# Attention scores of the second mixer, computed from rounded halves of queries and keys

### Which function is being tuned?

```python
def mixer_c(xn, w_in, ...):
    proj = xn @ w_in
    q = proj[..., :C_MIX].reshape(b, s, G, R, Dh)
    ...
    k_c, v_c, k_s, v_s, k_w, v_w = kvs
```

### Which lines change?

Keys are kept once for each set (`c_k`, in the rows of `squares`), without zeros; ScalarE rounds them to `c_k_high`, GpSimd subtracts to get `c_k_low`. Both halves of the 128 rows hold the same 64 dimensions of a key. The scaled queries (in the rows of `branch_out`, four tiles in turn) are rounded by ScalarE and their rest is taken by GpSimd; a head's rounded queries take 64 rows of `c_q_parts`, their rest the other 64. One product with `c_k_high` thus gives rounded and rest of the queries at once, and a second one with `c_k_low` adds to it. Each unit has four fp32r products in place of two fp32 products. The compressed scores stay in fp32.

```diff
@@ ScalarE @@
+        for g in range(2):
+            act.wait_ge(*sig.emptied("c_k", g))
+            act.copy(t.c_k_high[:, g], t.c_k[:, g]).then_inc(s.c_k_rounded, 1)
+        def query_high(m):
+            act.wait_ge(*sig.emptied("c_q", m))
+            for odd in range(2):
+                rows = slice(64 * odd, 64 * odd + 64)
+                act.copy(t.c_q_parts[rows, (2 * m + odd) % (2 * Q_TILES), :], t.c_qT[rows, m % Q_TILES, :]).then_inc(s.c_q_rounded, 1)
+        query_high(0)
...
+            if i % 4 == 1 and i <= 25:
+                query_high(i // 4 + 1)
@@ TensorE, causal_units @@
-            pe.matmul(b[:, 0:P], q[:, 0:P], k[:, 0:P], start=True, stop=True)
-            pe.matmul(b[:, P:3 * P], q[:, P:2 * P], k, start=True, stop=True).then_inc(s.unit_scored, 1)
+            for n, part in enumerate(k):
+                matmul(b[:, 0:P], q[:, 0:P], part[:, 0:P], n == 0, n == len(k) - 1)
+            for n, part in enumerate(k):
+                ins = matmul(b[:, P:3 * P], q[:, P:2 * P], part, n == 0, n == len(k) - 1)
+            ins.then_inc(s.unit_scored, 1)
@@ TensorE, mixer_c @@
+            if u == 0:
+                pe.wait_ge(s.c_k_split, 2)
+            if u % 2 == 0:
+                pe.wait_ge(s.c_q_split, u // 2 + 1)
...
-        causal_units(C_FIRST, C_UNITS, lambda u: t.c_qT[:, u // 4, :], lambda u: t.c_kz[:, u % 2, (u // 2) % 2, u // 2 // NSA_R, :],
+        causal_units(C_FIRST, C_UNITS, lambda u: t.c_q_parts[:, u // 2 % (2 * Q_TILES), :],
+                     lambda u: [part[:, u % 2, u // 2 // NSA_R, :] for part in (t.c_k_high, t.c_k_low)],
@@ GpSimd @@
-    for place in (t.c_kcz, t.c_kz, t.c_vcb, t.c_hv4, t.c_pc):
+    for place in (t.c_kcz, t.c_vcb, t.c_hv4, t.c_pc):
         pool.memset(place[:], 0.0).then_inc(s.c_zeroed, 1)
+    for g in range(2):
+        pool.wait_ge(s.c_k_rounded, g + 1)
+        pool.tensor_tensor(t.c_k_low[:, g], t.c_k[:, g], t.c_k_high[:, g].bitcast(F32), ALU.subtract).then_inc(s.c_k_split, 1)
+    pool.wait_ge(s.c_k_split, 2)
+    for m in range(KD):
+        for odd in range(2):
+            rows, others = slice(64 * odd, 64 * odd + 64), slice(64 - 64 * odd, P - 64 * odd)
+            high = t.c_q_parts[rows, (2 * m + odd) % (2 * Q_TILES), :]
+            pool.wait_ge(s.c_q_rounded, 2 * m + odd + 1)
+            if 2 * m + odd > 0:
+                pool.wait_ge(s.c_q_split, 2 * m + odd)
+            pool.tensor_tensor(t.c_q_parts[others, (2 * m + odd) % (2 * Q_TILES), :], t.c_qT[rows, m % Q_TILES, :], high.bitcast(F32), ALU.subtract).then_inc(s.c_q_split, 1)
```

More of the change, by code:

```diff
@@ L464 @@
     "a_padded a_zeroed a_convolved a_conv_scaled a_k_roped a_k_spread_act a_k_spread_dve a_q_roped "
-    "c_zeroed c_blocks c_gates_turned c_gelu_in c_gelu_out c_hid_out c_projected c_cmp_scored c_cmp_topped c_cmp_exped "
+    "c_zeroed c_k_rounded c_k_split c_q_rounded c_q_split c_blocks c_gates_turned c_gelu_in c_gelu_out c_hid_out c_projected c_cmp_scored c_cmp_topped c_cmp_exped "
     "c_cmp_weighted c_cmp_turned c_cmp_copied "
@@ L512, in __init__ @@
         self.mT = sb("branch_out", [P, KD, TT])
+        self.c_k = self.sq[:, :, X1].rearrange("p (i g) n -> p i g n", i=2)
+        self.c_qT = self.mT[:, 3:3 + Q_TILES, X1]
         self.cols = sb("norm_columns", [P, 8])
@@ L551, in __init__ @@
                 self.c_vcb = sb("c_vc", [P, NSA_G, NSA_R, DH], own)
-                self.c_kz = sb("c_k", [P, 2, 2, NSA_G, SEQ], own)
+                self.c_k_high = sb("c_k_high", [P, 2, NSA_G, SEQ], own, F32R)
+                self.c_k_low = sb("c_k_low", [P, 2, NSA_G, SEQ], own, F32R)
+                self.c_q_parts = sb("c_q_parts", [P, 2 * Q_TILES, SEQ], own, F32R)
                 self.c_val = sb("c_v", [P, 2, 2 * NSA_G * DH], own)
                 self.c_gates = sb("c_gates", [P, 2, 3 * NSA_H], own)
-                self.c_qT = sb("c_q", [P, KD, SEQ], own)
                 self.c_cs = sb("c_cmp_raw", [P, NSA_G, 2, NSA_R, N_CMP], own)
@@ L677 @@
 CMP_UNIT, CMP_COLS, CMP_N = 2, 3 * P, 2 * NSA_R * N_CMP
+Q_TILES = 4
 C_OUT_AT = {25: 0, 26: 1, 27: 2, 28: 3, 29: 4, 30: 5, 33: 6}
@@ L1619, in mixer_c @@
                 dve.tensor_tensor(t.c_blk[64 * half:64 * half + 64, j], src, place, ALU.add).then_inc(s.c_blocks, 1)
-        dve.wait_ge(s.c_zeroed, 5)
+        dve.wait_ge(s.c_zeroed, 4)
         for g in range(2):
@@ L1624, in mixer_c @@
                 rows = slice(64 * odd, 64 * odd + 64)
-                to = [t.c_kz[64 * half:64 * half + 64, g, half].rearrange("p (m h) t -> p m h t", h=2)[:, :, odd, :] for half in range(2)]
+                to = [t.c_k[64 * half:64 * half + 64, g].rearrange("p (m h) t -> p m h t", h=2)[:, :, odd, :] for half in range(2)]
                 scaled(to[0], view[rows], rows, 2)
@@ L1637, in queries @@
             dve.wait_ge(*sig.product("c_q", m))
-            emptied(dve.scalar_tensor_tensor(t.c_qT[:, m, :], bank_of("c_q", m)[:, 0:SEQ], DH ** -0.5,
+            emptied(dve.scalar_tensor_tensor(t.c_qT[:, m % Q_TILES, :], bank_of("c_q", m)[:, 0:SEQ], DH ** -0.5,
                                              t.mT[:, 0, X1], ALU.mult, ALU.mult), "c_q", m)
@@ L2503, in out_of @@
             return bank(4 + u // 2 % 2)[half, 0:SEQ], True, True
-        causal_units(0, A_UNITS, lambda u: t.a_qT[0:MLA_QD, u, :], lambda u: t.a_kT[0:MLA_QD, u, :],
+        causal_units(0, A_UNITS, lambda u: t.a_qT[0:MLA_QD, u, :], lambda u: [t.a_kT[0:MLA_QD, u, :]],
                      lambda u: (t.a_val[:, 0, 64 * u:64 * u + 64], t.a_val[:, 1, 64 * u:64 * u + 64]), out_of, between)
@@ L2580, in scored_too @@
                     first = CMP_COLS + NSA_R * N_CMP * tile + 2 * N_CMP * (j % 2)
-                    ins = pe.matmul(bank(u % 2)[:, first:first + 2 * N_CMP], t.c_qT[:, j, P * tile:P * tile + P], t.c_kcz[:, :, g, :],
+                    ins = pe.matmul(bank(u % 2)[:, first:first + 2 * N_CMP], t.c_qT[:, j % Q_TILES, P * tile:P * tile + P], t.c_kcz[:, :, g, :],
                                     start=True, stop=True)
```

### What does the profiler show before the change?

The page is one execution under the profiler, slowest core; times in us unless marked ns, Lnnn a source line. Parts: engine busy times, 40 slices in busy tenths (PEclk is TensorE's granted clock), DMA queues, the critical chain, the costliest instruction groups (busy, mean ns, idle before and its releaser), DMA issues.

```text
span 1165.1 us, 18952 instructions
## 1 busy us (share of the span) xinstructions
PE 1088.7 (93%) x7878; PEld 1007.3 (86%) x7878; DVE 720.8 (62%) x1332; ACT 533.7 (46%) x918; POOL 20.3 (2%) x28
## 2 busy tenths in 40 slices
PE   7999989999999889998999999899999899998886
PEld 7988889999998788878999999899878679797876
DVE  4688676555555848875665555677737735645543
ACT  4444545454443426554454444444325444235452
POOL 0000000000002000000000000000000010000000
PEclk8999999999999889999999999989989979899888
DMA  8443325555552331114365555233323224332201
GB/s 333 149 148 142 109 93 182 196 181 194 200 185 73 140 114 37 38 37 158 136 217 182 181 181 181 109 146 112 142 95 109 74 73 145 113 110 104 71 2 37
DMA packets 22900, 152.27 MB, mean 131 GB/s; under 512 B 2360, under 2 KB 4552, under 8 KB 5152
## 3 DMA queue, kind: packets, MB, share of 16 engines
q1 hardware_dynamic: 20784, 144.71, 34.8%
q10 hardware_dynamic: 1632, 4.64, 1.1%
q0 software_dynamic: 400, 1.72, 0.4%
HBM read 150.00 MB, written 1.07 MB: 130 GB/s over the span
## 4 chain that ended last, share of the span: by engine, by line
PE 80%; DVE 10%; ACT 6%; issue 3%; DMA 1%; ACTq 0%; DVEq 0%
PE psum L2226 70%; DVE weights_low L1255 3%; ACT weights_high L722 2%; PE psum L2390 2%; PE psum L2389 1%; PE psum L2546 1%; PE psum L2400 1%; DMA params<-params_dram 1%; PE psum L2692 1%; PE psum L2694 1%; PE psum L2720 0%; DVE c_k L1355 0%; DVE branch_out L1292 0%; ACT d_prob L1065 0%; PE psum L2581 0%
## 5 line engine op out<-in xcount | busy, mean ns | idle before, releaser
L1255 DVE TENSOR_TENSOR weights_low<-weight_ring,weights_high 128x1024 fp32r<-128x1024 f32 x273 | 330.9, 1224 | 220.7 <-ACT weights_high L722 219.5
L2226 PE MATMUL psum<-operand_high,weights_high 128*128 128x256 f32 (+1 forms) x1240 | 374.8, 302 | 29.7 <-DVE weights_low L1255 11.9
L722 ACT CAST weights_high<-weight_ring 128x1024 fp32r<-128x1024 f32 x273 | 282.5, 1045 | 238.3 <-PE psum L2226 217.1
L2226 PE MATMUL psum<-operand_high,weights_low 128*128 128x256 f32 (+1 forms) x1240 | 358.4, 289 | 0.0
L2226 PE MATMUL psum<-operand_low,weights_high 128*128 128x256 f32 (+1 forms) x1240 | 358.0, 289 | 0.0
L2226 PEld LDWEIGHTS psum<-operand_high,weights_high 128*128 128x128 f32 x1240 | 243.0, 196 | 35.9 <-issue 15.8
L2226 PEld LDWEIGHTS psum<-operand_low,weights_high 128*128 128x128 f32 x1240 | 242.3, 195 | 2.2
L2226 PEld LDWEIGHTS psum<-operand_high,weights_low 128*128 128x128 f32 x1240 | 242.1, 195 | 0.0
L2226 PE MATMUL psum<-hidden_high,weights_high 128*128 128x256 f32 x512 | 144.1, 281 | 0.0
L2226 PE MATMUL psum<-hidden_low,weights_high 128*128 128x256 f32 x512 | 143.2, 280 | 0.0
L2226 PE MATMUL psum<-hidden_high,weights_low 128*128 128x256 f32 x512 | 143.1, 279 | 0.0
(11 more groups left out here) (370 smaller groups left out, 1566.7 us busy)
## 6 DMA issues: line engine op xcount, KB each, us to landing
weight_ring<-weights_dram SPq DMA_DIRECT2D x137, 1024.0 KB, 4.8
constants<-constants_dram ACTq DMA_DIRECT2D x1, 2152.0 KB, 8.1
d_bias<-by_distance_dram POOLq DMA_DIRECT2D x1, 1664.0 KB, 7.5
residual<-x_t_dram ACTq DMA_DIRECT2D x2, 512.0 KB, 7.3
out_t<-squares SPq DMA_DIRECT2D x2, 512.0 KB, 3.0
constants<-constants_dram ACTq DMA_DIRECT2D x1, 945.0 KB, 9.4
params<-params_dram ACTq DMA_DIRECT2D x1, 347.0 KB, 8.2
identity<-constants_dram ACTq DMA_DIRECT2D x1, 64.0 KB, 7.8
```

Of the source, the lines that this page charges most:

```text
L722: nc.scalar.copy(t.w_high[:, n % SPLITS, :], raw).then_inc(s.weights_rounded, 1)
L1255: nc.vector.tensor_tensor(t.w_low[:, n % SPLITS, :], raw, t.w_high[:, n % SPLITS, :].bitcast(F32), ALU.subtract).then_inc(s.weights_split, 1)
L2226: return pe.matmul(out, lhs, rhs, start=start, stop=stop, skip_group_check=True)
```

### How fast was the old version?

| what | before |
|---|---|
| median of 3 runs | 1165.54 us (1164.21 to 1165.93) |
| the profiled execution's own time | 1166.48 us |
| span of that execution | 1165.1 us |
| TensorE busy (share of the span) | 1088.7 us (93%) |
| VectorE busy | 720.8 us (62%) |
| ScalarE busy | 533.7 us (46%) |
| GpSimd busy | 20.3 us (2%) |
| TensorE's share of the chain that ended last | 80% |
| the 32 units: first and last score product start at | 424.3 and 517.9 us |
| clearing of the zero-filled keys on GpSimd, 128x4096 | 3.5 us |
| a subtraction on GpSimd, 128x272, to fp32r | 754 ns |

### What happened to the run time?

About level: a run takes 0.24% less time than it did.

The changed kernel takes 1162.7 us (median of 20 runs, 1157.62 to 1163.2), the kernel before in the same comparison 1164.83 us (20 runs, 1161.71 to 1166.91). The ratio of the two is 0.9976, with a 95% interval of 0.9965 to 0.9986; it is that of the means of these runs (1161.81 and 1164.65 us). That is 0.24% or 2.8 us faster (1.6 to 4.1), where 8 us were forecast. The medians alone lie 2.1 us apart.

The account below looks back on a forecast made before the run. The prediction took TensorE to set the pace of the 32 units: 6 to 12 us gained from cheaper score products, less 1 us for VectorE's waits, gave 1157.5 us, range 1152.5 to 1163.5 us.

Parts of the forecast that it names:

- the sum: Over the 32 units: four fp32r products for 0.85 us of fp32 scores gain 0.19 to 0.38 us a unit, 6 to 12 us.
- TensorE sets the pace of the units: In the 32 units TensorE is busy without a gap from 470 to 517 us; one unit follows the other after 2.78 us.
- Four fp32r products cost 0.47 to 0.66 us in place of 0.85: In each unit's scores: two 256-column products cost 0.23 us, 128-column ones 0.117 to 0.21 us each; gain 0.19 to 0.38 us.
- VectorE takes back about 1 us: In the units VectorE needs about 2.2 us each, under TensorE's 2.4 to 2.6; 1 us is taken off for its waits.
- The new rounding stays off the chain: Before and in the units: ScalarE's idle 3.94 us takes two key copies, GpSimd ends near 417 us, query rounding finds room.
- The rival: TensorE's waits pull its clock down: In the units TensorE waits for VectorE or GpSimd, its clock falls, kernel about 1171 us; chance of slower 0.07.
- All that the units gain stays gained: Around the units: the 6 to 12 us gain was put all on the chain, with no term for the work around them.

### Why the forecast missed the size

**The main cause.** Each of the 32 units (the attention of one head over one key set) gains 0.20 us of TensorE time, not the 0.28 that I put in the sum, since the products of 128 keys gain nothing. With the 128-key scores alone put back to fp32 the units took 88.11 us against the change's 87.93 us and 93.07 us before: practically the whole gain comes from the 256-key scores. Products of 128 keys follow each other at 0.11 us in either type, the time from one weight load to the next. By the 256-column products (0.117 us in fp32r, 0.43 us for two records in fp32) 128 columns would take about 0.06 us in fp32r and 0.11 us a record in fp32, an estimate in proportion to the columns; neither is longer than the load. The rest of the 0.42 us that the chain showed for the 128-key scores is a hand-over of about 0.20 us after the weighing, present before and after.

The sum thus had 9 us for the products where 6.2 came. These 2.8 us too much are a little over half of the 5.2 us by which the forecast of 8 us missed the 2.8 measured. Most of the rest was lost outside the units, above all behind them, in code that the change doesn't touch; the last point below follows it.

Point by point, with the units counted from 0:

- *TensorE sets the pace of the units, through scores, query part, turning and weighing.* Right for the kernel before and for most units after. Before, TensorE is busy 47.00 of the 47 us from 470 to 517; a plain unit (from the start of unit 8 to that of unit 9) fell by 0.19 us with the change and by another 0.23 us when the products with the keys' rest were left out too. After the change four units wait for other engines.
- *Four fp32r products cost 0.47 to 0.66 us in place of 0.85, so 32 units gain 6 to 12 us.* This is the step that failed. The measured cost is 0.66 us (from 472.16 to 472.82), the end of the range that has no gain from 128 keys, and 0.20 us times 31 is 6.2 us. I took the middle of the range, where the trace held a warning: the fp32 pieces for 128 and 256 keys cost 0.42 and 0.43 us, nearly the same for half the columns. A cost that doesn't fall with the columns isn't the columns' alone. And with 0.20 us of hand-over in the 0.42, its half, 0.21, was not the price of one record; that is 0.11 us. The 256-key part was priced about rightly: with it alone in fp32r a plain unit fell from 2.68 to 2.49 us, by 0.19, where 0.43 less 0.23 was put.
- *VectorE takes back about 1 us.* The size was right: units 6, 14, 22 and 25 gained 1.1 us less than plain units (0.48, 0.16, 0.15 and 0.31). The reason given, a mean load of 37.10 of 47 us, was not what decides it: at units 6, 14 and 22 the chain shows a burst of 1.46 us on VectorE, at unit 25 the rounding of an output tile. The first five units, in part at the lower clock, gained 1.1 us together, about what five plain units gain.
- *The new rounding stays off the chain.* Right. With the rounding kept and its products gone the kernel took 1.0004 of the time before, and with the query rounding cut to the first tile the units took 87.96 us against 87.93.
- *The rival: TensorE's waits pull its clock down.* It did not happen in the units. From 470 to 517 us the granted clock stayed at 1.00, that is 2.4 GHz, though TensorE idled 1.15 us there, and from 431 to 440 us it was 0.62 before and after. (With the products with the keys' rest left out too, one execution had 0.50 from 424.20 to 431 us where the change's had 0.75; nothing shows whether the shorter units brought that about.)
- *All that the units gain stays gained.* The forecast had no term for the work around them. In the pair of profiles it is not so. The first unit starts 0.36 us later and the branch after the units ends 4.8 us earlier, but the span is only 3.4 us shorter.

The last point can be followed in the traces. The first squares after the output product, in the chain of the kernel before and then of the changed one:

```profile
546.58 0.39 ACT squares L783
```

```profile
541.76 0.39 ACT squares L787
```

That is 4.82 us earlier. Later, the window from 890 to 960 us, first of the kernel before, then of the changed one, then of the kernel with the 128-key scores in fp32, then with all scores in fp32 and the rounding kept; the third column from the end is the granted clock:

```profile
890.00:960.00 70.00, 64.59 (x414) 50.27 (x413) 39.58 (x106) 31.73 (x83) 4.36 (x5) 0.90 0.23 81
```

```profile
890.00:960.00 70.00, 64.61 (x395) 50.04 (x394) 37.91 (x96) 30.24 (x76) 4.36 (x5) 0.85 0.21 76
```

```profile
890.00:960.00 70.00, 64.58 (x405) 50.67 (x404) 38.37 (x97) 30.76 (x74) 4.36 (x5) 0.88 0.23 78
```

```profile
890.00:960.00 70.00, 64.58 (x395) 49.87 (x395) 38.95 (x106) 30.18 (x78) 4.36 (x5) 0.85 0.20 70
```

The code behind the units is the same in all four. TensorE is busy for the same time, but in the changed kernel more of it falls at 1.2 GHz than before, and fewer products are done (395 records against 414). One window doesn't decide, though: with all scores in fp32 it shows 0.85 and 395 records too, and yet the rest behind the last unit took 647.5 us, as before the change (647.7), for in that execution the clock was 1.00 from 530 to 600 us where it was 0.95 before.

What goes with the rest's length is the whole time that TensorE's clock was low in it, added up from the clock records of the traces: 61.4 us in the kernel with the 128-key scores in fp32, whose rest took 646.1 us; 64.0 before and 64.0 with all scores in fp32 (647.7 and 647.5); 67.4 in the changed kernel, 67.6 without the products with the keys' rest and 67.4 with the query rounding cut (649.1, 649.2 and 649.0). So 1.3 us of the gain are lost behind the units in this pair of profiles, with 3.4 us more at the lower clock.

The single runs bear this out. At one and the same mean granted clock of 0.956, nine of 26 further runs of the kernel before took 1166.2 to 1166.7 us, and five of the 20 runs of the changed one took 1162.1 to 1163.1, 3.8 us apart by their medians; at 0.958 it was 1165.5 to 1165.9 (five runs) against 1160.7 and 1161.3. The changed kernel was at 0.956 or below in 12 of its 20 runs, the kernel before in 10 of the 26. Whether an earlier end of the units brings the lower clock about as a rule, or whether it is the luck of these runs, stays open: the kernel with all scores in fp32 and the one with only the 128-key scores in fp32, whose units differ by 5 us, were both at 0.956 or below in 5 of 10 runs.

The accounts: 6.2 us from the products, less 1.1 for the waits of four units, make the 5.1 us of the units. Less 0.4 for a later start and 1.3 behind the units, 3.4 us remain in the profiles. The comparison of many runs has 2.8 us (1.6 to 4.1).

### What carries over to other kernels?

Before a product is priced by its columns, compare two of different widths in the trace: where 128 and 256 columns cost the same, something other than the columns is being paid, here a weight load or a hand-over, and a cheaper type may not help the narrow one. Convert the wide products first; leaving the narrow ones cost 0.2 us of 88 here. Where a second engine is at 80% of the pace, look for its largest burst and not at its mean alone: here three of the four units that fell short had such a burst in their chain. And where a gain is a few microseconds in a thousand, compare runs of the same granted clock.

### What did the runs show of the hardware that was not expected?

An fp32 product with 128 columns costs what two fp32r products with 128 columns cost, two loads of 0.11 us; with 256 columns it costs 0.43 us, against 0.117 us for one fp32r product. The Trainium skill, "FP8 and Floating Point Precision", section "TensorE Precision Notes", has true fp32 as four passes; 0.43 / 0.117 is 3.7, so the trace roughly agrees at 256 columns. At 128 columns the factor of one fp32 product to one fp32r product falls to 2, with the loads at 0.11 us each in both.

When the last weighing product, with 64 weight columns, is followed by the scores with 128, 0.17 us pass in which the loads wait for nothing that the profile shows. From 440 us on this holds in each of the 23 or 24 such places of a trace, in all six kernels, whatever the type of the product that follows.
